# A transformer step in float32: layer norms and the first two weight units after them, cut into two halves of the tokens

**Trace summary.** How to read it: one execution, slowest core, us unless ns; L and a number is a source line. 1 busy time by engine, 2 the same in 40 slices (tenths; PEclk the granted TensorE clock), 3 DMA queues, 4 the chain that set the end, 5 groups by cost and what they waited for, 6 DMA issues and landing times.

```text
span 2410.5 us, 42104 instructions
## 1 busy us (share of the span) xinstructions
PE 2256.6 (94%) x17383; PEld 2149.2 (89%) x17383; DVE 923.2 (38%) x1178; ACT 672.2 (28%) x937; POOL 265.6 (11%) x246
## 2 busy tenths in 40 slices
PE   7999999787999999799999979999899979999997
PEld 7999999787999999799999979998744469999996
DVE  3233332676333323433333242377333363333224
ACT  2222221333322222232222132222222252222222
POOL 0000022105000002200000220210101050000122
PEclk8999999899999999899999989999889989999998
DMA  4233332122222232242223232576734212232321
GB/s 129 79 119 120 104 90 88 45 73 70 70 87 87 87 102 84 59 150 86 87 87 98 85 132 79 184 253 194 242 126 134 66 58 83 87 88 87 101 85 49
DMA packets 376316, 248.90 MB, mean 103 GB/s; under 512 B 7862, under 2 KB 360478, under 8 KB 375694
## 3 DMA queue, kind: packets, MB, share of 16 engines
q1 hardware_dynamic: 366151, 209.99, 29.4%
q0 software_dynamic: 10096, 37.94, 4.5%
HBM read 230.63 MB, written 22.35 MB: 105 GB/s over the span
## 4 chain that ended last, share of the span: by engine, by line
PE 85%; DVE 6%; DMA 4%; issue 2%; ACT 2%; SPq 1%; POOL 1%; DVEq 0%; ACTq 0%; POOLq 0%
PE pair L622 72%; PE pair L642 3%; PE pair L992 3%; DMA t_w_raw<-in_attn_w_kv 3%; DVE t_stream L1504 1%; PE pair L917 1%; PE pair L759 1%; DVE t_work L1506 1%; PE pair L1015 1%; PE pair L1025 1%; ACT t_w_hi L1098 1%; DVE t_u_sum L1546 1%; PE pair L924 1%; DVE t_w_lo L1394 0%; PE pair L1032 0%
## 5 line engine op out<-in xcount | busy, mean ns | idle before, releaser
L1394 DVE TENSOR_TENSOR t_w_lo<-t_w_raw,t_w_hi 128x1024 fp32r<-128x1024 f32 (+2 forms) x302 | 421.9, 1397 | 774.0 <-ACT t_w_hi L1098 773.9
L622 PE MATMUL pair<-t_x_hi,t_w_hi 128*128 128x272 f32 x2944 | 615.2, 291 | 12.4 <-DVE t_w_lo L1394 9.9
L622 PE MATMUL pair<-t_x_lo,t_w_hi 128*128 128x272 f32 x2944 | 610.4, 288 | 0.0
L622 PE MATMUL pair<-t_x_hi,t_w_lo 128*128 128x272 f32 x2944 | 609.4, 288 | 0.0
L1098 ACT ACTIVATE t_w_hi<-t_w_raw 128x1024 fp32r<-128x1024 f32 (+2 forms) x302 | 336.2, 1113 | 912.6 <-PE pair L622 854.3
L622 PEld LDWEIGHTS pair<-t_x_hi,t_w_hi 128*128 128x128 f32 x2944 | 462.5, 189 | 14.6 <-ACT t_elementwise L1145 6.4
L622 PEld LDWEIGHTS pair<-t_x_lo,t_w_hi 128*128 128x128 f32 x2944 | 467.9, 190 | 0.0
L622 PEld LDWEIGHTS pair<-t_x_hi,t_w_lo 128*128 128x128 f32 x2944 | 462.6, 189 | 0.0
L622 PE MATMUL pair<-t_h_hi,t_w_hi 128*128 128x272 f32 x1408 | 292.2, 289 | 0.0
L622 PE MATMUL pair<-t_h_lo,t_w_hi 128*128 128x272 f32 x1408 | 290.3, 287 | 0.0
L622 PE MATMUL pair<-t_h_hi,t_w_lo 128*128 128x272 f32 x1408 | 290.0, 287 | 0.0
(11 more groups left out here) (222 smaller groups left out, 2173.6 us busy)
## 6 DMA issues: line engine op xcount, KB each, us to landing
t_w_raw<-in_ffn_w SPq DMA_DIRECT2D x176, 512.0 KB, 3.8
t_w_raw<-in_ffn_w SPq DMA_DIRECT2D x64, 704.0 KB, 4.5
t_cached<-in_cache_kv_w POOLq DMA_DIRECT2D x16, 1024.0 KB, 8.6
t_cached_v<-in_cache_kv_w POOLq DMA_DIRECT2D x16, 1024.0 KB, 7.8
t_w_raw<-in_attn_w_kv SPq DMA_DIRECT2D x24, 512.0 KB, 7.2
t_w_raw<-in_attn_w_q SPq DMA_DIRECT2D x12, 512.0 KB, 3.9
scratch_bias_rows<-scratch_bias_row SPq DMA_DIRECT2D x12, 384.0 KB
t_w_raw<-in_pool_w_in SPq DMA_DIRECT2D x8, 512.0 KB, 3.7
```

Of the source, the lines that this page charges most:

```text
L622: m = nc.tensor.matmul(out[:, j, 0:HALF], w[:, at + k, :], a(k)[:, j * HALF:(j + 1) * HALF], start=first and k == 0 and n == 0, stop=last ...
L1394: nc.vector.tensor_tensor(wlo[s][:, 0:k, :], raw[s][:, 0:k, :], whi[s][:, 0:k, :].bitcast(F32), ALU.subtract).then_inc(lo_made[s], 1)
```

**Old kernel.**

| what | value |
|---|---|
| time, median of 3 runs (lowest to highest) | 2411.59 us (2408.76 to 2417.56) |
| the profiled execution: time, span | 2412.17 us, 2410.5 us |
| busy: TensorE, VectorE, ScalarE, GpSimd | 94%, 38%, 28%, 11% |
| chain that ended last: TensorE, VectorE, DMA | 85%, 6%, 4% |
| mean granted TensorE clock | 0.959 of full speed |

**Reference program.**

```python
x = layer_norm(ALPHA * x + 0.5 * swiglu(x, w13, w2), g, b)       # "up" and "down"; four times
x = layer_norm(ALPHA * x + pool_mixer(x, ...), g, b)             # "pin", "pgrp", "pout"; once
x = layer_norm(ALPHA * x + dilated_mixer(x, kv, ...), g, b)      # "q", "kv", attention, "wo"; once
def layer_norm(x, g, b):
    mu = mean(x, axis=-1); var = mean(square(x - mu), axis=-1)
    return (x - mu) * rsqrt(var + LN_EPS) * g + b
def swiglu(x, w13, w2):
    gate, up = split(x @ w13, 2, axis=-1)
    return (silu(gate) * up) @ w2
```

**Modification.** The six norms run in two halves of the tokens. The last chunk of a down stage (the last pair of chunks of pout and wo) is computed first for tokens 0 to 271, then for the others, and the norm's sums for the first half are formed between the products of the second. The products of the next stage's first two units run by halves: both units on the first half of the tokens, then both on the second. For this, unit 1 gets weight buffers of its own (`whi2`, `wlo2`), laid over the end of the hidden buffer, and the PSUM pairs `pc` and `pd`. ScalarE and VectorE interleave the steps of the norm's halves with the rounding of the weights of both units; GpSimd centres two of the eight chunks instead of five. The output's rows are formed by halves as well. The diff, cut to its core:

```diff
@@ -64,9 +64,36 @@
 RES = ("down0", "pout", "down1", "down2", "wo", "down3")
+PAIRS = ("pout", "wo")
+NORMED = ("pin", "up1", "up2", "q", "up3")
+def second(stage, i):
+    return stage in NORMED and isinstance(i, int) and i == 1
+def coming(stage, i):
+    if stage in NORMED and isinstance(i, int) and i < 2:
+        return (stage, 2) if i == 0 else (None, 0)
+    return (stage, i + 1)
+def reused(stage, i):
+    return i - 1 if stage in NORMED and isinstance(i, int) and i == 2 else i
...
@@ -267,6 +294,10 @@
         rh.close()
         ytok = sb(rh, "y_tok", [P, QB + 1, D])
         rh.close()
+        sb(rh, "before_second", [P, 2 * FC * T - 4 * DC * P])
+        whi2 = [sb(rh, f"w_hi_second{s}", [P, DC, P], F32R) for s in range(2)]
+        wlo2 = [sb(rh, f"w_lo_second{s}", [P, DC, P], F32R) for s in range(2)]
+        rh.close()
         rx.close()
...
@@ -500,13 +536,13 @@
             stream("up2", 0)
             stream("up2", 1)
-            sp.wait_ge(x_ready, 4 * DC)
+            sp.wait_ge(x_ready, 6 * DC)
             for n, part in enumerate((xhi, xlo)):
                 sp.dma_start(xs_d.ap()[n], part[:].rearrange("p c t -> p (c t)").bitcast(F32)).then_inc(xs_out, 16)
             stream_all("up2", 2)
             stream_all("down2")
             stream("q", 0)
-            sp.wait_ge(res_made, DC * RES.index("down2") + DC)
+            sp.wait_ge(res_made, RBASE["down2"] + 9)
             sp.wait_ge(xs_out, 32)
             for n, part in enumerate((yhi, ylo)):
...
@@ -630,20 +666,61 @@
             def stream_xl(k):
                 return xlo[:, k, :]
-            def first_units(stage, count):
+            def sums(stage, j):
+                n = RES.index(stage)
+                def add(out, a, first):
+                    return nc.tensor.matmul(out[:, j, 0:HALF], invd[:], a[:, hcols(j)], start=first, stop=not first)
+                pe.wait_ge(acc_made, ABASE[stage] + (16 if j and stage in PAIRS else 14))
+                add(pc, accs, True)
+                add(pd, accq, True)
+                pe.wait_ge(res_made, RBASE[stage] + (8 if j == 0 else 10 if stage in PAIRS else 9))
+                add(pc, x[:, DC - 1, :], False).then_inc(stats, 1)
+                pe.wait_ge(sq_made, RBASE[stage] + (8 if j == 0 else 10 if stage in PAIRS else 9))
+                add(pd, sg, False).then_inc(stats, 1)
+            def half_products(u, s, j, k):
+                hi, lo = (whi, wlo) if u == 0 else (whi2, wlo2)
+                for n, (w, a) in enumerate(((hi[s], xhi), (hi[s], xlo), (lo[s], xhi))):
+                    m = nc.tensor.matmul(ps[2 * u + s][:, j, 0:HALF], w[:, k, :], a[:, k, hcols(j)],
+                                         start=k == 0 and n == 0, stop=k == DC - 1 and n == 2)
+                if j == 1 and k == DC - 1:
+                    m.then_inc(w_used[s], 1)
+            def first_units(stage, normed):
+                n = RES.index(normed)
+                ready = 2 * DC * n
+                pe.wait_ge(lo_made[0], FIRST[stage] + 1)
+                for k in range(3):
+                    pe.wait_ge(x_ready, ready + k + 1)
+                    half_products(0, 0, 0, k)
+                    if k == 1:
+                        sums(normed, 1)
+                pe.wait_ge(lo_made[1], FIRST[stage] + 1)
+                for k in range(3):
+                    half_products(0, 1, 0, k)
+                for k in range(3, DC):
+                    pe.wait_ge(x_ready, ready + k + 1)
+                    for s in range(2):
+                        half_products(0, s, 0, k)
+                pe.wait_ge(ln_sq, 2 * n + 1)
+                pe.wait_ge(ln_mean, 2 * n + 1)
+                pe.wait_ge(ln_var, 2 * n + 1)
                 for s in range(2):
-                    pe.wait_ge(lo_made[s], FIRST[stage] + 1)
-                for k in range(DC):
-                    pe.wait_ge(x_ready, count - DC + k + 1)
+                    pe.wait_ge(lo_made[s], FIRST[stage] + 2)
+                    for k in range(DC):
+                        half_products(1, s, 0, k)
+                pe.wait_ge(ln_sq, 2 * n + 2)
+                pe.wait_ge(ln_mean, 2 * n + 2)
+                pe.wait_ge(ln_var, 2 * n + 2)
+                for u, k in ((0, 0), (1, 0), (0, 1), (1, 1), (0, 2), (1, 2), (0, 3), (0, 4), (0, 5), (0, 6), (0, 7),
+                             (1, 3), (1, 4), (1, 5), (1, 6), (1, 7)):
+                    pe.wait_ge(x_ready, ready + DC + k + 1)
                     for s in range(2):
-                        for n, (w, a) in enumerate(((whi[s], xhi), (whi[s], xlo), (wlo[s], xhi))):
-                            for j in range(2):
-                                m = nc.tensor.matmul(ps[s][:, j, 0:HALF], w[:, k, :],
-                                                     a[:, k, j * HALF:(j + 1) * HALF],
-                                                     start=k == 0 and n == 0, stop=k == DC - 1 and n == 2)
-                        if k == DC - 1:
-                            m.then_inc(w_used[s], 1)
+                        half_products(u, s, 1, k)
...
@@ -721,17 +806,33 @@
-                with pe.Fori(2, DC, 2) as i:
+                with pe.Fori(2, DC - 2, 2) as i:
                     chunk(i, pa)
                     chunk(i + 1, pb)
-            def linear(stage, hi, lo, evac, ready=None, each=None):
+                chunk(DC - 2, pa)
+                pe.wait_ge(res_made, RBASE[stage] + DC - 2)
+                for j in range(2):
+                    for s in range(2):
+                        pe.wait_ge(lo_made[s], base + DC)
+                        for k in range(KH):
+                            for n, (w, a) in enumerate(((whi[s], hhi), (whi[s], hlo), (wlo[s], hhi))):
+                                m = nc.tensor.matmul(pb[:, j, 0:HALF], w[:, k, :], a[:, KH * s + k, hcols(j)],
+                                                     start=s == 0 and k == 0 and n == 0,
+                                                     stop=s == 1 and k == KH - 1 and n == 2)
+                            if j == 1 and s == 0 and k == 2:
+                                sums(stage, 0)
+                        if j == 1:
+                            m.then_inc(w_used[s], 1)
+                        elif s == 1:
+                            m.then_inc(half_done, 1)
...
-            def norm(stage):
-                n = RES.index(stage)
-                def add(out, a, first):
-                    for j in range(2):
-                        m = nc.tensor.matmul(out[:, j, 0:HALF], invd[:], a[:, j * HALF:(j + 1) * HALF],
-                                             start=first, stop=not first)
-                    return m
-                pe.wait_ge(acc_made, ACCS * (n + 1))
-                add(pc, accs, True)
-                add(pd, accq, True)
-                pe.wait_ge(res_made, DC * (n + 1))
-                add(pc, x[:, DC - 1, :], False).then_inc(stats, 1)
-                pe.wait_ge(sq_made, DC * (n + 1))
-                add(pd, sq, False).then_inc(stats, 1)
+                if stage not in PAIRS:
...
@@ -1093,17 +1182,24 @@
                     return
                 u = FIRST[stage] + i
                 act.wait_ge(raw_in[s], 16 * (u + 1))
+                if second(stage, i):
+                    for n in range(2):
+                        act.wait_ge(w_used[n], FIRST[stage])
+                    nc.scalar.activation(whi2[s][:], raw[s][:, 0:DC, :], ACT.Copy).then_inc(hi_made[s], 1)
+                    return
                 if not (stage == "up0" and first_turn(i)):
-                    act.wait_ge(w_used[s], u)
+                    act.wait_ge(w_used[s], FIRST[stage] + reused(stage, i))
                 nc.scalar.activation(whi[s][:, 0:KT[stage], :], raw[s][:, 0:KT[stage], :], ACT.Copy) \
...
@@ -1161,10 +1258,19 @@
                 turn(FC - 1, AFTER[stage], 0)
             def square(stage, c, i):
-                act.wait_ge(res_made, DC * RES.index(stage) + i + 1)
+                act.wait_ge(res_made, RBASE[stage] + i + 1)
                 if not first_turn(i):
-                    act.wait_ge(acc_made, ACCS * RES.index(stage) + 2 * i)
+                    act.wait_ge(acc_made, ABASE[stage] + 2 * i)
                 nc.scalar.activation(sq[:], x[:, c, :], ACT.Square).then_inc(sq_made, 1)
+            def last_squares(stage, j):
+                if stage in PAIRS:
+                    act.wait_ge(res_made, RBASE[stage] + 7 + 2 * j)
+                    act.wait_ge(acc_made, ABASE[stage] + 12)
+                    nc.scalar.activation(sq[:, hcols(j)], x[:, DC - 2, hcols(j)], ACT.Square).then_inc(sq_made, 1)
+                act.wait_ge(res_made, RBASE[stage] + (8 + 2 * j if stage in PAIRS else 8 + j))
+                nc.scalar.activation(sg[:, hcols(j)], x[:, DC - 1, hcols(j)], ACT.Square).then_inc(sq_made, 1)
             def root_table():
...
@@ -1174,27 +1280,63 @@
             def norm(stage, k):
-                act.wait_ge(stats, 2 * RES.index(stage) + 1)
```

(243 more changed lines are left out.)

142 lines of the change are left out of this document (71 added, 71 removed).

**Predicted.** TensorE was taken to bound the kernel, waiting at five boundaries where the change acts. Gains of 20 (down boundaries), 14 (pout, wo), 0 (q), 5 (last norm, output) and 4 (clock) summed to 43 us: 2368 us, range 2345 to 2395.

**Outcome.** The kernel needs nearly the same time, 0.48% less.

The changed kernel takes 2400.27 us (median of 4 runs, 2400.04 to 2402.09) against 2413.57 us for the kernel before beside it (median of 4, 2408.76 to 2417.56). The ratio is 0.9952, 95% interval 0.9931 to 0.9974. That is a gain of 0.5% (13.3 us by the medians), against a forecast of 43 us (1.8%).

What follows compares the result with a forecast made beforehand.

Steps and rivals of the forecast that it cites:

- The sum: Whole kernel: gains of 20 + 14 + 0 + 5 + 4 = 43 us, giving 2368 us.
- 10 us at the two ordinary down boundaries: Down0 to pin and down1 to up2: 10 us gained at each, allowing for waits between the engines.
- the strongest way to the other side: Every boundary: late weights stall ScalarE and VectorE as at q, time ends near 2430 us; slower given 0.04.
- almost nothing is saved: Boundary down2 to q: gain 0, since ScalarE, in order, waits inside the norm for unit 1's late weights.
- the 15.9 us: At q: time from issue until unit 1's weights land, behind the copies of the x parts.
- After pout and wo, 7 us each: Boundaries pout to up1 and wo to up3: 7 us gained at each, their cover being shorter.
- A better granted clock about 4: TensorE's granted clock improves with the change, gaining about 4 us.
- some 15 us after the last product: At a boundary: VectorE feeds the first half's last chunk some 15 us after the previous stage's last product.
- the last norm and the output were to gain 5 us: End of the kernel: the last norm and the output gain about 5 us.
- the 8 us of idle time: At a boundary: some 8 us of TensorE idle time remain in pieces after the change.
- the estimate of 0.44 us: VectorE: a half-width operation takes 0.44 us against 0.74, more than half.
- the sum of 12.6 us waits: Five boundaries: TensorE idles 12.6 us at each until the first normalized chunk arrives, 63.0 us in all.

**Why the prediction was wrong.**

The direction was right and the size was not: 43 us were forecast, and the time fell from 2413.57 to 2400.27 us. The change acts at five boundaries between stages; each is measured below over the same 540 TensorE instructions, from the last chunk of one stage into the first units of the next. The sum gave the boundaries down0 to pin and down1 to up2 a gain of 10 us each, and they lost 1.8 and 0.7 us. It gave the two after pout and wo 7 us each, and they gained 2.5 and 2.3. It gave down2 to q nothing, and that boundary lost 2.5 us. Together the five gained nothing (441.3 and 441.5 us).

**The main cause: weights that the change wants sooner still stood in SyncE's queue behind 4.4 MB of other transfers.** Running two units on half the tokens moves the need for up2's unit 2 and q's unit 1 forward, but the store and the copies of the x parts kept their places ahead of these loads. The weights landed 14.46 and 13.93 us after issue; TensorE stood 5.78 us in up2, and in q 12.48 us behind a ScalarE that waited 10.6 us inside the norm (units are counted from 0). With the loads moved ahead of those transfers, and nothing else altered, the changed kernel took 2379.08 us, 21 us less, and the two boundaries fell from 88.4 and 90.4 to 80.1 and 78.0 us. Most of that, 12.4 us, is at q, where the sum had counted on no gain. The same move in the kernel before gave 0.9997 of its time (0.9987 to 1.0007), so this wait came with the change. The Trainium skill ("DMA: Bandwidth & Descriptors", section "Queues, rings and completion order") says that on each DMA engine descriptors are consumed in ring order; the traces agree, with 14 us for weights that otherwise take 3.9 us. They landed at 1038.11 and 1434.11 us, just behind the last transfer ahead of them (1036.35 and 1432.30). The move lets these loads also be issued sooner, by 18.3 us at up2 and 2.4 us at q within the stretch; which of the two counts for more was not run.

**The step that failed** is the gain of "10 us at the two ordinary down boundaries", down0 to pin and down1 to up2. Neither was ordinary.
- Down1 to up2 has the store in its queue. The prediction had seen late weights at q and put them down for every boundary only as the strongest way to the other side; it did not look for the other transfer in the same queue. Once the store stood behind the weights, this boundary gained 7.6 us (87.7 to 80.1).
- Down0 to pin is followed by pooling on VectorE, which starts when pin's first unit is complete and sets the time to the group products. By halves that unit ends late, since unit 1's first half runs before unit 0's second: the pooling's first sum began at 470.54 us against 470.86 us before, though the kernel was 4.1 us ahead. With unit 0 finished first, and nothing else altered, this boundary fell from 90.7 to 83.5 us and the kernel took 2396.76 us; with the queue mended too it took 83.1 us, and the kernel 2372.94 instead of 2379.08 us.

**At q, "almost nothing is saved"** had the right mechanism, ScalarE in order behind late weights; the boundary lost 2.5 us (87.9 to 90.4). The figure behind it was another load's: the 15.9 us were a tile of kv's weights, 95 us later. The tiles meant took 13.9 and 14.8 us, so the step held, but by luck in its figure. With the loads ahead of the copies the boundary took 78.0 us.

**After pout and wo, 7 us each** were forecast, and 2.5 and 2.3 us came. The mechanism was right and the size off. Only one weight tile's half products, 24 after pout and 12 after wo, cover the norm's start there, and TensorE still waited 3.87 and 5.38 us for the first chunk. Its idle time fell by 5.6 and 5.1 us, of which the same products gave 3.1 and 2.7 us back by running longer.

**"A better granted clock about 4"** had the wrong sign. Before, a boundary's half clock (1.2 of 2.4 GHz) lay in large part over time in which TensorE waited; after, the waits are short but the half clock stays, and now falls on useful products. Over the five boundaries TensorE worked at half clock for 31.4 us before and 57.0 us after. From down0 to pin the 117 products that end the first units took 0.143 us each, against 0.126 at full clock. In windows around the five boundaries TensorE's idle time fell by 16.8 us (76.7 to 59.9), and its busy time rose by 17.8 us (364.35 to 382.10). The 25.6 us more at half clock account for some 11 us of that, an estimate from up0, where two products take 0.45 us at half clock and 0.25 us at full clock.

How much of the forecast this lost is open. With unread products put into the short waits, and the queue in its new order, the five boundaries took 413.5 instead of 420.5 us in the profiles, yet the kernel took 2378.82 us against 2379.08 without them. In the kernel before, where one long wait precedes the work, 52 such products in each wait gave 0.9962 of its time (0.9950 to 0.9975), and the five boundaries were 6.5 us shorter. The Trainium skill ("TensorE: Matmul & The Clock Gate", section "What's actually happening") says that the gate follows how busy the array has recently been; the traces agree, with a clock of 0.92 becoming 1.00 from pout to up1 once the wait was filled.

**What held:** the first half's last chunk was put at some 15 us after the last product and came at 15.3 us; the last norm and the output were to gain 5 us and gained 5.1. Of the 8 us of idle time that were to remain in pieces, five waits with 5.0 us in all remained from down0 to pin. Not foreseen were 4.1 us ahead of down0's last chunk, 2.5 of them in up0, whose first unit no longer waits for both weight tiles. With the queue and pin's order mended the kernel took 2372.94 us, near the 2368 us that the sum had given, but in part by luck: q gained 7.8 us there, for which the sum had nothing, while the two down boundaries gained 14.2 of 20 us and those after pout and wo 3.2 of 14.

**What to carry to other kernels.**

When a change lets an engine start sooner, list everything that it will want sooner, and follow each back through its queue: a transfer that was harmless ahead of the weights can become the wait. Ask also who consumes the reordered result; finishing two units together delays whoever needs only the first. Count the busy time of the same work beside the idle time: here what the waits lost, slower products took back. Price each boundary by itself: the sum of 12.6 us waits looked uniform, but two of the five boundaries had a store or copies in their queue and one had its limit on another engine.

**What the runs showed of the hardware.**

- Useless work can pay: 52 unread products in each 12.6 us wait held the granted clock at 0.98 to 1.00 instead of 0.90 to 0.92 and made the kernel before about 10 us faster, 6.5 us of it at the boundaries of the profiled execution. In the changed kernel with its queue reordered, where the waits are under 2 us at most boundaries, such products made the boundaries 7.0 us shorter in the profiles, but the kernel's time does not show it.
- Many short waits cost clock too: from down1 to up2, with the queue reordered, no wait was longer than 1.8 us, and the granted clock was still 0.94 over 80 us.
- Half-width steps on VectorE cost more than half, as the estimate of 0.44 us had it: a step over 272 columns takes 0.43 to 0.44 us by itself, against 0.72 for 544. In a row one starts every 0.35 us, against 0.64.
